# Attention with the exponential tiles as the stationary side of the weight-value products

**Trace summary.** One profiled execution on the slowest core, in us unless ns is written; L12 is line 12 of the kernel. 1 busy time (PEld: TensorE's weight loads), 2 busy tenths in 40 slices (PEclk: granted clock), 3 DMA queues, 4 the chain that ended last, 5 costly groups with the idle time before them and its releaser, 6 DMA issues.

```text
span 1456.6 us, 28382 instructions; the slowest of 8 cores (1447.3 to 1456.6 us)
## 1 busy us (share of the span) xinstructions
PE 1283.7 (88%) x10096; PEld 570.4 (39%) x10096; DVE 839.2 (58%) x1270; ACT 819.0 (56%) x1053; POOL 143.4 (10%) x187
## 2 busy tenths in 40 slices
PE   2466988878789888989999998999999999999997
PEld 1453333333233333333333333454444444444443
DVE  1476777886678777888777773584121121223443
ACT  5254987877789887988899981374111111111101
POOL 1000211211021221110000000120000000000000
PEclk9978999998999999999999999999999999999999
DMA  9942331310221211322243439664345331113331
GB/s 211 249 84 59 59 67 30 60 59 9 52 43 36 51 29 35 69 52 47 46 72 69 72 72 206 128 181 166 66 80 87 59 73 30 29 58 116 116 116 58
DMA packets 24224, 116.50 MB, mean 80 GB/s; under 512 B 3581, under 2 KB 3734, under 8 KB 19990
## 3 DMA queue, kind: packets, MB, share of 16 engines
q0 software_dynamic: 9072, 65.54, 25.5%
q1 hardware_dynamic: 15014, 49.14, 10.2%
HBM read 163.42 MB, written 16.78 MB: 124 GB/s over the span
## 4 chain that ended last, share of the span: by engine, by line
PE 65%; DVE 10%; DMA 9%; issue 8%; ACT 6%; POOL 2%; DVEq 0%; SPq 0%; ACTq 0%; POOLq 0%
PE PS L417 39%; PE PS L775 10%; PE PS L497 8%; DVE SB L944 6%; PE PS L513 5%; ACT SB L903 4%; DMA x_scratch<-SB 3%; DMA SB<-w_kv 3%; DMA SB<-w_mix 2%; POOL SB L1286 1%; DVE SB L955 1%; DMA SB<-x 1%; DVE SB L952 1%; DVE SB L1011 1%; PE PS L619 1%
## 5 line engine op out<-in xcount | busy, mean ns | idle before, releaser
L417 PE MATMUL PS<-SB 128*128 128x512 bf16 (+1 forms) x3328 | 760.7, 378 | 54.1 <-DVE SB L944 12.7
L903 ACT ACTIVATE SB<-PS 128x1024 bf16<-128x1024 f32 x576 | 559.8, 1040 | 72.8 <-PE PS L497 64.1
L944 DVE TENSOR_TENSOR SB<-SB 128x2048 bf16<-128x2048 bf16 (+8 forms) x531 | 464.7, 886 | 62.1 <-POOL SB L1286 8.8
L417 PEld LDWEIGHTS PS<-SB 128*128 128x128 bf16 x3328 | 307.2, 99 | 454.6 <-issue 165.0
L944 DVE TENSOR_TENSOR SB<-PS,SB 128x512 f32<-128x512 f32 (+3 forms) x262 | 172.1, 674 | 333.4 <-PE PS L417 246.9
L497 PE MATMUL PS<-SB 64*64 64x512 bf16 x2304 | 238.7, 403 | 19.6 <-ACT SB L903 15.8
L934 ACT ACTIVATE SB<-PS 128x512 f32<-128x512 f32 x88 | 52.4, 597 | 241.2 <-PE PS L417 237.2
L513 PE MATMUL PS<-SB 64*64 64x512 bf16 x2304 | 173.7, 386 | 14.1 <-DVE SB L944 13.6
L775 PE MATMUL PS<-SB 128*128 128x512 bf16 x704 | 152.1, 379 | 1.0 <-DVE SB L944 1.0
L497 PEld LDWEIGHTS PS<-SB 64*64 64x64 bf16 x2304 | 72.1, 106 | 152.1 <-issue 128.2
L775 PEld LDWEIGHTS PS<-SB 128*128 128x128 bf16 x704 | 68.7, 98 | 84.4 <-issue 1.5
(11 more groups left out here) (68 smaller groups left out, 405.5 us busy)
## 6 DMA issues: line engine op xcount, KB each, us to landing
SB<-w_mix POOLq DMA_DIRECT2D x32, 896.0 KB, 9.0
SB<-x SPq DMA_DIRECT2D x32, 512.0 KB, 10.4
SB<-w_ada POOLq DMA_DIRECT2D x12, 1024.0 KB, 10.4
SB<-w_gu POOLq DMA_DIRECT2D x11, 1024.0 KB, 9.7
x_scratch<-SB SPq DMA_DIRECT2D x16, 512.0 KB, 6.2
SB<-x_scratch SPq DMA_DIRECT2D x16, 512.0 KB, 3.2
out<-SB SPq DMA_DIRECT2D x16, 512.0 KB, 2.6
SB<-w_dn POOLq DMA_DIRECT2D x2, 2048.0 KB, 20.9
```

Of the source, the lines that this page charges most:

```text
L417: ins = h.matmul(out, lhsT=lhs(k), rhs=rhs(k), start=k == 0, stop=k == n - 1 and not more)
L903: h.activation(out=PT(n), in_=bank((n % 2) * 2, 2), func=AF.Exp, scale=1.0).then_inc(s["exp"], 1)
L944: return h.tensor_tensor(out=out, in0=a, in1=b, op=op)
```

**Timings so far.**

| | before |
|---|---|
| time, median of 3 | 1460.22 us (1459.05 to 1461.06) |
| the profiled execution's own time | 1458.17 us |
| its span, slowest core | 1456.6 us (cores 1447.3 to 1456.6) |
| TensorE busy | 1283.7 us (88%) |
| VectorE busy | 839.2 us (58%) |
| ScalarE busy | 819.0 us (56%) |
| Exp, 576 of 128x1024 | 1040 ns each |
| VectorE adds and products, first form 128x2048 bf16, 531 | 464.7 us |
| scores products, 2304 of 64x64 by 512 columns | 238.7 us busy |
| value products, 2304 of 64x64 by 512 columns | 173.7 us busy |

**Computes.**

```
q_blk: (b, 128, 4 kv heads, 4 in group, 64);  k, v: (b, 2304, 4, 64)
s = einsum('bqkgd,btkd->bkgqt', q_blk, k) * 64 ** -0.5
p = softmax(s, axis=-1)
o = einsum('bkgqt,btkd->bqkgd', p, v)
```

**Modification.** The scores of a step become two products of 64 rows by 128 columns instead of four of 64 by 64. In the weight-value products the exponential tile is now the stationary operand (128 keys by 128 queries), and V with a column of ones the moving one, 65 columns: eight products per step, whose 65th column is the softmax sum. Two products with zeros open the two accumulation banks in each unit. The result has queries on partitions; VectorE takes reciprocals, scales it to bf16, TensorE transposes it (four 128x128) and VectorE copies it to `attnT`. The pair sums, `den`, `turn` and `spread` go. Three kinds of PSUM reads, turned queries ("qt"), Fourier inputs ("f") and channel products ("ch"), move from ScalarE to VectorE, and the Fourier input buffer `fb` becomes two.

```diff
@@ scores
-            for kc in range(2):
-                for hh in range(2):
-                    ins = h.matmul(PS[kc * 64:kc * 64 + 64, (b0 + hh) * 512:(b0 + hh + 1) * 512],
-                                   lhsT=kT[hh * 64:(hh + 1) * 64, p, kt * 128 + kc * 64:kt * 128 + kc * 64 + 64],
-                                   rhs=qT[hh * 64:(hh + 1) * 64, qb, c, :], start=True, stop=True)
+            for hh in range(2):
+                ins = h.matmul(bank(b0 + hh), lhsT=kT[hh * 64:(hh + 1) * 64, p, kt * 128:kt * 128 + 128],
+                               rhs=qT[hh * 64:(hh + 1) * 64, qb, c, :], start=True, stop=True)
@@ weight-value products
-            for rr_ in range(2):
-                for hh in range(2):
-                    hd = 2 * p + hh
-                    ins = h.matmul(PS[hh * 64:(hh + 1) * 64, (4 + rr_) * 512:(5 + rr_) * 512],
-                                   lhsT=V[rr_ * 64:(rr_ + 1) * 64, kt, hd * 64:hd * 64 + 64],
-                                   rhs=PT(n)[rr_ * 64:(rr_ + 1) * 64, hh * 512:(hh + 1) * 512],
-                                   start=kt == 0, stop=kt == NKT - 1)
+            for hh in range(2):
+                if kt == 0:
+                    h.matmul(bank(4 + hh)[:, 0:260], lhsT=zeros, rhs=kT[:, 0, 0:260], start=True, stop=False)
+                for t in range(4):
+                    ins = h.matmul(bank(4 + hh)[:, t * 65:t * 65 + 65], lhsT=PT(n)[:, hh * 512 + t * 128:hh * 512 + t * 128 + 128],
+                                   rhs=V[:, kt, 2 * p + hh, 0:65], start=False, stop=kt == NKT - 1 and t == 3)
@@ TensorE: den, turn and spread go
-        def den(u, b):
-            w.wait_ge(s["add"], 8 * u + 8)
...
-        def turn(u, b):
...
-        def spread(u, b):
...
+        def turn_values(u, b):
+            w.wait_ge(s["ave"], u + 1)
             take(b)
             for t in range(4):
-                ins = h.matmul(bank(b)[:, t * 128:(t + 1) * 128], lhsT=sel[:, t, :], rhs=rT[u % 2], start=True, stop=True)
-            ins.then_inc(s["spr"], 1)
+                ins = h.transpose(out=bank_bf(b)[:, t * 128:(t + 1) * 128], in_=att[u % 2][:, t * 128:(t + 1) * 128], identity=ident)
+            ins.then_inc(s["turn"], 1)
@@ VectorE
-        def pair_sum(k):
...
-                tt(acc, acc, pt, ALU.add).then_inc(s["add"], 1)
...
         def read_values(u):
-            xs = xss[u % 2]
+            sums, pairs = rr[u % 2].rearrange("p (h t) -> p h t", h=2), read_pairs()
             w.wait_ge(s["av"], NKT * u + NKT)
-            copy(xs, bank(4)).then_inc(s["avc"], 1)
-            w.wait_ge(s["avc"], u + 1)
-            tt(xs, xs, bank(5), ALU.add).then_inc(s["ave"], 1)
+            if u >= 2:
+                w.wait_ge(s["ave"], u - 1)
+                w.wait_ge(s["turn"], u - 1)
+            h.reciprocal(out=sums, in_=pairs[:, :, :, 64]).then_inc(s["rp"], 1)
+            w.wait_ge(s["rp"], u + 1)
+            tt(att[u % 2].rearrange("p (t h d) -> p h t d", t=4, h=2), pairs[:, :, :, 0:64],
+               sums.unsqueeze(3).to_broadcast([128, 2, 4, 64]), ALU.mult).then_inc(s["ave"], 1)
+        def turned_values(u, b):
...
+            copy(attnT[u // 8][:, u % 8, :], bank_bf(b)[:, 0:512]).then_inc(s["attn"], 1)
@@ VectorE reads "qt", "f" and "ch" in ScalarE's place
+            elif kind == "qt":
+                w.wait_ge(s["hrT"], NKP + i + 1)
+                copy(q_out(i), bank_bf(b)[:, 0:512].rearrange("p (c t) -> p c t", c=4)).then_inc(s["hrTq"], 1)
+            elif kind == "f":
...
+                copy(fbs[fg % 2][:, tb * 512:(tb + 1) * 512], bank(b)).then_inc(s["fe"], 1)
+            elif kind == "ch":
...
+                copy(G[:, fg, a, :, :].rearrange("p a c -> p (a c)"), bank(b)).then_inc(s["che"], 1)
```

More of the change, by code:

```diff
@@ L37 @@
 SEMS = """const scond scbc tabk tabq ac acd modp sq ln rs xn xT hTe hTd mod kps vps ve qps hsq hw hred had hr hrT hrTe
- kln krs qra qrs fps fe fs ff ch che gx gxe pq pqe pp ppd px pxd ar arh ard
- qk exp av add avc ave den rp turn rT spr attn m0 m1 m2 m3 t0 t2 d1 d3 mt
+ hrTq kln krs qra qrs fps fe fs ff ch che gx gxe pq pqe pp ppd px pxd ar arh ard
+ qk exp av ave rp turn attn m0 m1 m2 m3 t0 t2 d1 d3 mt
  po eg x1 pg pu sg act pd dg dx drs fin
- d_cond d_ident d_badac d_gcols d_gk d_tabk d_gq d_cs d_alt d_altc d_sel d_gfin d_brow d_dft d_wkv d_wf d_wo d_wd""".split()
+ d_cond d_ident d_badac d_gcols d_gk d_tabk d_gq d_cs d_alt d_altc d_gfin d_brow d_dft d_wkv d_wf d_wo d_wd""".split()
 RINGS = dict(d_x=10, d_ada=4, d_wq=2, d_tabq=2, d_wm=5, d_x1=8, d_out=4, d_wgu=2)
@@ L122, in plan @@
     for u in range(NU):
-        shorts += [(9 * (u + 1) + 2, "den", u), (9 * (u + 1) + 4, "turn", u), (9 * (u + 1) + 6, "spr", u)]
+        shorts.append((UB * (u + 1) + 2, "turn", u))
     slots = [[] for _ in range(NB)]
@@ L163, in plan @@
     for tb in range(3):
-        assert end["m0", tb * 8] > end["spr", tb * 8 + 7] + 1
+        assert end["m0", tb * 8] > end["turn", tb * 8 + 7] + 1
     left = [s[1:] for s in shorts]
-    assert not longs and left == [("den", 31), ("turn", 31), ("spr", 31)], (longs[:4], left)
+    assert not longs and left == [("turn", 31)], (longs[:4], left)
     return slots, end
@@ L206, in build @@
     dftl_d = din("dft_l", [4, 128, 2048], BF16)
-    sel_d = din("den_sel", [24, 512], BF16)
     alt_d = din("dft_alt", [1, 512], BF16)
@@ L260, in build @@
     place[0] += 24
-    ones = const(BF16, (2, 128))
+    zeros = const(BF16, (128,))
     scond_bc = const(BF16, (8, 128))
@@ L277, in build @@
     kT = sb(77.5, BF16, (2, NKT * 128))
[L278 to L281, removed]
+    V = sb(86.5, BF16, (NKT, NKV, 66))
+    PT2 = [sb(96 + 4 * i, BF16, (2048,)) for i in range(4)]
     alt = sb(123.5, BF16, (512,), 0, 1)
     GX = sb(124.5, BF16, (4, 128), 0, 1)
-    sel = sb(125.5, BF16, (4, 128), 0, 24)
-    rT = [sb(126.5 + 0.25 * i, BF16, (128,), 0, 24) for i in range(2)]
     rr = [sb(127 + i / 16, F32, (8,)) for i in range(2)]
-    rt = [sb(127.125 + i / 16, F32, (8,)) for i in range(2)]
-    rh = [sb(127.25 + i / 16, BF16, (3, 8)) for i in range(2)]
+    att = [sb(121.5 + i, BF16, (512,)) for i in range(2)]
     attnT = [sb(127.5 + 8 * i, BF16, (8, 512)) for i in range(4)]
@@ L291, in build @@
     YT = sb(159.5, BF16, (4, 2048))
-    fb = sb(143.5, F32, (2048,))
+    fbs = [sb(o, F32, (2048,)) for o in (143.5, 112)]
     eo = sb(203.5, F32, (1024,))
@@ L303, in build @@
     mix_slot = [sb(o, BF16, (28, 128)) for o in (191.5, 143.5, 175.5, 127.5, 183.5)]
-    tsets = [(sb(203.5, F32, (512,)), sb(205.5, F32, (512,))), (sb(111.5, F32, (512,)), sb(113.5, F32, (512,))),
+    tsets = [(sb(203.5, F32, (512,)), sb(205.5, F32, (512,))), (sb(112, F32, (512,)), sb(114, F32, (512,))),
              (sb(119.5, F32, (512,)), sb(123.5, F32, (512,)))]
[L307 to L310, removed]
+    xr = [sb(53.5 + 4 * i, F32, (1024,)) for i in range(6)] + [sb(96 + 4 * i, F32, (1024,)) for i in range(4)]
+    xnb = [sb(o, BF16, (1024,)) for o in (112, 114, 49.5, 51.5)]
+    junk = [sb(o, BF16, (1024,)) for o in (116, 45.5)]
+    tabk = sb(118, F32, (NKT, 2, 64))
     ada_slot = [sb(127.5 + 8 * i, BF16, (8, 512)) for i in range(4)]
@@ L368, in per_head, with read_pairs, q_turned @@
         return v.unsqueeze(2).to_broadcast([128, 8, 64])
+    def read_pairs():
+        return PS[:, 2048:3072].rearrange("p (h x) -> p h x", h=2)[:, :, 0:260].rearrange("p h (t c) -> p h t c", c=65)
+    def q_turned(i):
+        return (s["hrTe"], NKP + i + 1) if i < 4 else (s["hrTq"], i - 3)
     def PT(n):
@@ L397, in pt_free @@
         if n >= 8:
-            u, j = divmod(n // 2 - 4, UB)
             h.wait_ge(s["av"], n - 7)
-            h.wait_ge(s["add"], 8 * u + max(j, 1))
     def tensor(h):
@@ L482, in turn_q @@
             ins.then_inc(s["hrT"], 1)
-            leave(b, (s["hrTe"], NKP + i + 1))
+            leave(b, q_turned(i))
         def qk(n):
@@ L488, in qk @@
             p, b0 = c // 4, (n % 2) * 2
-            w.wait_ge(s["hrTe"], NKP + q_ready(qb, c))
+            for i in (3, q_ready(qb, c) - 1):
+                w.wait_ge(*q_turned(i))
             if n >= 2:
@@ L509, in av @@
                 take(5)
-            for rr_ in range(2):
-                for hh in range(2):
-                    hd = 2 * p + hh
-                    ins = h.matmul(PS[hh * 64:(hh + 1) * 64, (4 + rr_) * 512:(5 + rr_) * 512],
-                                   lhsT=V[rr_ * 64:(rr_ + 1) * 64, kt, hd * 64:hd * 64 + 64],
-                                   rhs=PT(n)[rr_ * 64:(rr_ + 1) * 64, hh * 512:(hh + 1) * 512],
-                                   start=kt == 0, stop=kt == NKT - 1)
+            for hh in range(2):
[4 more added lines that the diff above has]
+                                   rhs=V[:, kt, 2 * p + hh, 0:65], start=False, stop=kt == NKT - 1 and t == 3)
             ins.then_inc(s["av"], 1)
             if kt == NKT - 1:
-                leave(4, (s["avc"], u + 1))
-                leave(5, (s["ave"], u + 1))
+                for hh in range(2):
```

(84 more changed lines are left out.)

**After the run.** Change in run time: -2.8%.

The changed kernel takes 1419.42 us (median of four executions) against 1459.84 us: ratio 0.9719, 95% interval 0.9700 to 0.9738. It is faster by about 40 us. One of the four, at 1601.54 us, had one die at a lower clock, and the ratio is of the other three, 1417.98 to 1420.27 us.

A forecast was written before the change was run, and what follows sets the result against it. TensorE and ScalarE were taken to bind attention together; 1.9 us more TensorE work a unit, 61 us in all, raises 622 to 683, with idle 698 of 710 us, so the kernel takes 1448 us, range 1400 to 1488.

The forecast's parts named there:

- TensorE and ScalarE bind together: Attention at 600 to 800 us: TensorE busy 186 of 200 us and ScalarE 182, so both bound it.
- TensorE's work would grow by 61 us: The 32 attention units: new products and switches, less dropped sums, turn and spread, add 1.9 us of TensorE a unit.
- switches of tile shape: TensorE in attention: 16 more changes of tile shape a unit at about 0.1 us each, 1.6 us a unit.
- The new value products: TensorE in attention: eight 65-column products a step at 34 ns, 0.26 us against 0.21 before; 0.9 us more a unit.
- Turning values: TensorE in each attention unit: turning the values adds 0.2 us.
- the term for waiting: Attention stage: TensorE work of 622 of 710 us becomes 683; with some 2% of idle, 698 us.
- The relief: VectorE in attention: removes pair sums, 94.1 us of the 600 to 800 us window, and the delays behind them.
- ScalarE's relief by 60 moved copies: Attention: copies of turned queries and Fourier tiles move to VectorE, an estimated 60 of 0.6 us, 37 us.
- The way to the slower side: Attention: a switch costs 0.15 us or a 65-column product 45 ns, TensorE binds throughout, 1485 us; slower overall had 0.34.

**Why the prediction was right in its direction and too small in its size.**

The main cause of the measured outcome: the old way of making the softmax sums cost 74 us, and the rest of the change, above all the new products, which bring the sums with them, gives back 34. With the sums of the kernel before left out altogether (7 of 8 pair sums, the products with ones, reciprocals, turn, spread and scaling), and its products kept, the kernel took 1385.5 us; the kernel before takes 1459.8 and the changed one 1419.4. The larger part of the 74 was not VectorE's adds but the chain behind them. With that chain alone left out the kernel took 1404.8 us (55 us less), with 7 of 8 pair sums alone left out 1426.0 us (34 us less). Of the rest of the change, the moved copies are worth nothing (1419.0 us with them back on ScalarE), and the second Fourier buffer was not measured by itself.

The prediction said that TensorE and ScalarE bind together, that dropping the pair sums relieves VectorE and takes TensorE's delays with it, and that TensorE pays in new work, so that 12 of 710 us are won in attention. Point by point:

- TensorE's work would grow by 61 us: it grew by about 47 us, 601 to 648. (This is packed work: each group of products at the tenth percentile of its start-to-start distances, times their number, from the first to the last Exp; what lies above is called waiting; the split is good to some 4 us.) Of the terms, switches of tile shape at 0.1 us held: with the scores alone made two products of 64 by 128 in the kernel before, scores to values went from 0.24 to 0.32 us and values to scores from 0.43 to 0.56. The new value products were priced at 34 ns by the products with ones and take 31 ns, 0.59 us for two steps with a switch against the predicted 0.62. Turning values cost 0.32 us a unit, not 0.2. The prediction left out that the old turn and spread caused switches of their own.
- The Trainium skill, in TensorEngine Tiling (Array Packing), section Key Properties, says: "Changing tiling mode (not just tile) drains the TensorE". This case's traces agree in so far as each change of tile shape costs time, 0.08 to 0.13 us; what TensorE does in that time they do not show.
- The step that failed is the term for waiting: "TensorE's work in the stage, 175 of 200 us ... or 622 us of 710, becomes 683; with some 2% of idle". It took busy time for work. A busy interval holds the tail of the matmul, under which short waits vanish, and time at the lower clock. The packed work before was 601 us of a stage of 726 us (the first Exp is at 140 us, not 160), and 124 us were waiting. Of these about 85 went, to 40 us; the prediction had 88 us of idle go to 15, which is 73. So the waits gave some 12 us more than forecast and the work grew by some 14 us less; with the forecast 12 us that makes the 38 us of the stage.
- The relief was put down to VectorE's pair sums, 94 us of 200, the largest row, and the chain behind them was priced as TensorE work alone, at 1.0 us a unit or 32 us, with nothing for waits. Left out by itself it gave 55 us, 27 of work and 26 of waiting. Its rows (products with ones 5.4 us, the reciprocals and small casts) look cheap. Its price is where it stands: each of its three products takes one of the two fill banks, and TensorE's next fill waits until VectorE has read it. One stall is 1.16 us in the timeline, with the scaling done at 644.47 us and the fill at 644.62. With the chain out and the pair sums kept, that distance from scores to fill fell from 1.55 to 0.32 us, while VectorE was nearly as busy (148.56 against 158.53 us of 200), and the fills' waits for VectorE over the stage fell from 25.1 to 0.5 us.
- The second Fourier buffer was given no price. In the kernel before ScalarE waits three times, 13.0 us in all, to write the one buffer:

```profile
ACT SB L786 <- DVE SB L955: 13.0, 3, 4.5
```

  The changed kernel has no such wait. One of the three is followed by a wait of 4.23 us of TensorE's scores. The buffer may thus have a share in the 40 us that was not measured; in the kernel without the pair sums and the chain, which still has one buffer, the three waits of TensorE's scores behind it add up to 8.7 us, an estimate of what it can be worth there.
- ScalarE's relief by 60 moved copies was priced at 37 us but not added to the sum, rightly: with the copies put back on ScalarE the kernel took 1419.0 us, no change.
- The way to the slower side (a switch of 0.15 us, or 65 columns at 45 ns) did not come: switches took 0.08 to 0.13 us and the products 31 ns. Its 1485 us also does not follow from its terms: 16 switches a unit at 0.05 us more are 26 us, or 1474 us; 144 products a unit at 11 ns more are 51 us, or 1499 us.

The granted clock rose too. At 300 to 400 us it was 0.88 before and is 0.93 after, at 150 to 300 us 0.94 and 1.00, at 400 to 600 us 0.97 and 1.00. One minus the clock, times the stretch, is 27 us before (9 + 12 + 6) and 7 us after; so by this estimate some 20 of the 85 us can be the clock; it was not tested by a run of its own. At 150 to 300 us all six kernels with one Fourier buffer have 0.94 to 0.97, and the two with two buffers, the changed one with its copies moved or back, have 1.00. In the changed kernel one sees what TensorE did before its clock was lower (timeline of TensorE; L481 turns queries):

```profile
306.03 1.04 PE L417 MATMUL PS<-SB 128*128 128x512 bf16 x4
309.48 0.58 PE L481 MATMUL PS<-SB 128*128 128x128 bf16 x4 [2.41 <-DVE SB L910]
309.99 0.61 PE L497 MATMUL PS<-SB 64*128 64x512 bf16 x2
310.53 1.06 PE L513 MATMUL PS<-SB 128*128 128x65 bf16 x16
311.52 0.61 PE L497 MATMUL PS<-SB 64*128 64x512 bf16 x2
```

After a wait of 2.41 us on VectorE the scores last 0.61 instead of 0.39 us and sixteen value products 1.06 instead of 0.66, the lower of the two levels, 1.2 GHz; the scores at 315.83 us are back at 0.39. This wait was thus paid for a second time, in slower products.

What stays open: the 15 us that the pair sums and the chain share were not taken apart, nor what the second Fourier buffer is worth, nor whether the chain with its products written to a bank of its own would cost only its 27 us of work.

**What to carry to other kernels.**

An operation that looks cheap in busy time can cost much more than that if it borrows a buffer that the binding engine needs next and gives it back only through another engine's queue: look at what the binding engine's idle time ends on, and at start-to-start distances, not at the share of busy time. A busy share of 88 to 93% on TensorE does not mean that only 7 to 12% can be won; take the close repeats of each group as its work and count the rest as waiting (here 124 us of a stage of 726, 17%). Before a product is given another tile shape, count the switches to its neighbours, 0.1 us each here, beside the columns.

**What the runs showed of the hardware.**

- Sixteen loads of 128 by 128, each with a product of 65 columns, follow each other every 31 ns at the full clock. By the fills, four products of 512 columns in 0.87 us, 65 columns alone are worth 27.6 ns (0.87 / 2048 * 65), so the load of a new stationary tile is all but hidden.
- A change of tile shape between 64 by 64, 64 by 128 and 128 by 128 costs 0.08 to 0.13 us; between two products of the same shape the distance is that of their columns (fill to a full product 0.87 us, to another shape 0.95 to 0.97).
- 51 us of extra TensorE work cost only some 20 us of time in the kernel before with its scores as 64 by 128, and leaving out the pair sums (34 us) and the chain (55 us) together gave 74: prices were not additive here.
